# Decay products later, output units block by block, and the sample rows' state products one token at a time among the u blocks of a hybrid decoder layer

## Chip, cores, metric

The kernel runs on the 8 cores of one Trainium2 chip. Each core works for itself on its part of the tokens and keeps a copy of all weights; nothing is exchanged between cores. The metric is the device time in microseconds of the slowest core.

## What is computed

One layer of a hybrid decoder, for 4 sequences of 2048 new tokens and for 128 running sequences with one token each (the sample rows). Cut to what matters:

```python
def _layer(x, ...):
    h = _rmsnorm(x, norm_pre_mix)
    proj = h @ w_in                        # q, k, v | gate | a, b | u
    qkv = silu(conv4(qkv_in)); q, k = l2norm(q), l2norm(k)
    beta = sigmoid(b_in); g = -exp(a_log) * softplus(a_in + dt_bias)
    o_a, s_new = core(q, k, v, g, beta, s0)        # gated delta rule
    o_a = _rmsnorm(o_a, norm_gdn_out) * silu(gate)
    pooled = trailing_mean(u, windows 2, 4, 8, 16) - u
    o_b = einsum(pooled, w_pool) * pool_scale
    mix = concatenate([o_a, o_b]) @ w_out
    x = x + _rmsnorm(mix, norm_post_mix)
    hm = _rmsnorm(x, norm_pre_mlp)
    ff = square(relu(hm @ w_up)) @ w_down
    return x + _rmsnorm(ff, norm_post_mlp), s_new, ...
```

For the prompt, `core` is the chunked form (chunks of 128 tokens here, with a triangular inverse by six doublings). For a sample row it is one step: the state S (128 x 128 per head, 8 heads) is multiplied with k and q, a correction is formed, and S gets a rank-one update. d_model is 2048, the feed-forward width 8192.

## The kernel before

**Tiling.** A core has half a sequence as its own 1024 tokens and 16 sample rows, together 1040 columns. If its half is the second, the first half (the prefix) is needed for the running state, so k and v are also computed for 1024 prefix tokens. Everything is held transposed: features on the 128 partitions, tokens along the free dimension. hT holds the normed prefix tokens at first (view hTp) and the mixed output later (view mixT, 16 channels of 128 features: 0 to 7 are filled by the gate blocks and the delta rule, 8 to 15 by the pooling). arena2 holds the normed own tokens (hTm) and later the squares and the feed-forward's hidden units. Columns are worked in three blocks of about 347 (`BLK`).

**Weights.** They come in units of 2048 x 256 (1 MB in bf16, cast on the way by GpSimd's DMA queue), four buffers `wbuf` in turn; a unit is loaded once the unit four before it is used up.

**Stage 1, the projections.** `tables()` lists blocks k = 0, 1, ... (`fb`), each 16 products of 128 x 128 weights with one column block, done in four quarters q: conv blocks for the prefix (0 to 47; the first 24 go column block by column block over four units), conv and gate blocks for the own tokens (48 to 143), 24 u blocks with the pooling products between (144 to 192), and then small blocks of one instruction group each, listed in `ONE`: "sn" (norms of the sample rows' q and k), "sp" (their pooling product), "gd" (their decays), "qk", four "r1" (the state products, 4 tokens x 8 heads each, L723), "os" (their output norm). A conv block goes: ScalarE copies the product out of PSUM (L1386), VectorE adds three shifted products (L999), ScalarE takes the tanh (L1389), VectorE multiplies (L985), SP writes the result to DRAM.
Beside the blocks run two lanes, one per half of the heads (hh = 0, 1): the chunked delta rule of 16 chunks each, a sequence of some 30 small steps per chunk (`lane_items`), most of which are 4 products of 128 x 128 (L835 and neighbours), then an eviction by VectorE (L1168) or ScalarE (L1463, L1465).
`schedule()` writes the one order in which every engine's queue carries all this: it counts an assumed time t, issues a lane step when its assumed inputs are due (`DEPS`), and a quarter of a block otherwise. Further items hang on a block and quarter: "N" (norm of prefix token group g) and "NM" (of own token group g), in the steps 0 (ScalarE squares, L1327), 1 (TensorE sums, L655; ScalarE's logarithm L1339 and exponential) and 2 (VectorE scales: sixteen L958 for N, one L962 for NM after a multiplication by GpSimd, L1653); "AB" (the products with the a and b columns for the decays, L668); "SC", "SG" (decay constants); and "S", the sample rows' steps. Each engine runs through the list in order, so what stands ahead of an item must be done first.
Before, AB of a group follows its norm directly: on TensorE `ab()` waits for n_h, VectorE's scaling of that group, and the first one waits for both wab and wpl (`w_c` at 32). The r1 blocks stand after the last u block; each needs 4 tokens' states (2 MB) in SS, which lies in arena2 where hTm was.

**Stage 2, output, feed-forward.** 8 output units, each 2 feature blocks by 3 column blocks; ScalarE evicts each product twice (copy and square), TensorE adds up the squares (`out_ss`, L895). Then for each column block: VectorE's `ms`, ScalarE's `rsqrt`, `mid_scale` (sixteen L1228), GpSimd's addition of the residual (L1666), ScalarE's square (L1515), TensorE's sum (`mid_ss`, L912), and `mid_h` (sixteen L1238), which gives the up products' input. Then up and down products in 8 groups (L869), and the last norm.

## Time and profile before

| | us |
|---|---|
| median of 3 runs | 2366.64 (2364.41 to 2393.77) |
| device time of the profiled execution | 2365.15 |
| its span, slowest core | 2363.5 |
| spans of the 8 cores | 2349.8 to 2363.5 |
| TensorE (PE) busy, matmuls | 1914.0 (81%) |
| TensorE weight loads | 1282.7 (54%) |
| VectorE (DVE) busy | 1115.8 (47%) |
| ScalarE (ACT) busy | 710.2 (30%) |
| GpSimd (POOL) busy | 595.5 (25%) |

The busy times are of one core, the slowest. A share of the span is a mean over stages: projections and delta rule lie before 1214 us, output products from 1214 to 1336, the middle normalization to about 1418, the feed-forward to the end. "<-" names the instruction whose end released the waiting engine. The granted clock is 1.0 at 2.4 GHz and 0.5 at 1.2 GHz.

### The profile page before, as it was taken

How to read it: one execution, taken by the hardware profiler on the slowest of the kernel's cores; microseconds unless marked ns; L12 is line 12 of the kernel's file. 1: busy time of each engine (PE TensorE's matmuls, PEld its weight loads, DVE VectorE, ACT ScalarE, POOL GpSimd, SP SyncE). 2: the span in 40 equal slices, each digit the busy share in tenths (PEclk: the TensorE clock that was granted, in tenths of full speed). 3: DMA queues.
4: the chain of work that ended last, by engine and by line, in shares of the span. 5: the costliest groups of instructions: out<-in, count | busy, mean ns of one | idle time of the engine just before them, and what ended most of it. 6: DMA issues, size and time to landing. Idle time of an engine off the chain costs nothing.

```text
span 2363.5 us, 41575 instructions; the slowest of 8 cores (2349.8 to 2363.5 us)
## 1 busy us (share of the span) xinstructions
PE 1914.0 (81%) x14370; PEld 1282.7 (54%) x14370; DVE 1115.8 (47%) x2089; ACT 710.2 (30%) x1475; POOL 595.5 (25%) x660
## 2 busy tenths in 40 slices
PE   1665557788787778775979759999999999999994
PEld 1333335555555555443956436666666666666662
DVE  2555556677747775675110373333333323232357
ACT  1433455665445553443123322101001010101021
POOL 1003443644155535452100250202020202010011
PEclk9787779999999999997569879999999999999997
DMA  9224322113333233124213477454545454444636
GB/s 200 66 57 106 85 50 59 32 37 68 74 62 67 51 73 61 32 50 124 83 46 72 96 179 157 90 108 90 108 92 110 96 112 94 98 81 72 146 73 179
DMA packets 142264, 208.76 MB, mean 88 GB/s; under 512 B 47696, under 2 KB 122704, under 8 KB 127184
## 3 DMA queue, kind: packets, MB, share of 16 engines
q0 software_dynamic: 15584, 105.45, 25.2%
q1 hardware_dynamic: 126480, 100.65, 15.1%
q8 instruction: 125, 2.05, 0.4%
q14 instruction: 75, 0.61, 0.1%
HBM read 274.56 MB, written 38.27 MB: 132 GB/s over the span
## 4 chain that ended last, share of the span: by engine, by line
PE 62%; DVE 16%; issue 9%; ACT 6%; DMA 4%; POOL 2%; DVEq 1%; ACTq 0%; SPq 0%; POOLq 0%
PE pb L869 42%; PE pb L737 8%; PE pb L835 4%; DVE arena L999 4%; PE pb L723 2%; DMA wpl<-w_pool 2%; DVE arena L1168 2%; DVE arena L1228 1%; DVE arena L1292 1%; DVE arena L1017 1%; PE pb L771 1%; DVE hT L1238 1%; DVE hT L958 1%; DVE arena L985 1%; ACT arena L1389 1%
## 5 line engine op out<-in xcount | busy, mean ns | idle before, releaser
L869 PE MATMUL pb<-hT,wbuf 128*128 128x347 bf16 (+1 forms) x3840 | 577.3, 313 | 28.3 <-DVE hT L1238 26.9
L869 PEld LDWEIGHTS pb<-hT,wbuf 128*128 128x128 bf16 x3840 | 377.9, 98 | 224.5 <-issue 29.5
L869 PE MATMUL pb<-arena,wbuf 128*128 128x347 bf16 (+1 forms) x3072 | 468.3, 313 | 0.0
L869 PEld LDWEIGHTS pb<-arena,wbuf 128*128 128x128 bf16 x3072 | 300.3, 98 | 155.7
L737 PE MATMUL pb<-arena,wbuf 128*128 128x350 bf16 (+5 forms) x1920 | 336.4, 319 | 28.7 <-DVE arena L999 22.3
L1509 ACT ACTIVATE arena<-pb 128x347 bf16<-128x347 f32 (+1 forms) x192 | 88.2, 459 | 698.7 <-PE pb L869 698.7
L835 PE MATMUL pb<-arena 128*128 128x128 bf16 x2176 | 191.3, 231 | 107.9 <-DVE arena L1168 60.9
L1268 DVE TENSOR_TENSOR arena<-arena,pb 128x347 f32<-128x347 f32 (+1 forms) x336 | 172.3, 516 | 207.8 <-PE pb L869 207.8
L999 DVE SCALAR_TENSOR_TENSOR arena<-pb,pvh,arena 128x347 f32<-128x347 f32 (+3 forms) x360 | 205.2, 570 | 102.9 <-ACT arena L1386 83.1
L737 PEld LDWEIGHTS pb<-arena,wbuf 128*128 128x128 bf16 x1920 | 178.9, 99 | 121.7 <-issue 41.3
L835 PEld LDWEIGHTS pb<-arena 128*128 128x128 bf16 x2176 | 150.2, 104 | 169.3 <-issue 152.2
L1256 DVE TENSOR_TENSOR arena<-arena 128x347 bf16<-128x347 bf16 (+1 forms) x192 | 68.6, 363 | 356.1 <-ACT arena L1509 356.1
L1548 POOL DMA_DIRECT2D wbuf<-w_units x68 | 39.4, 580 | 669.3 <-PE pb L869 419.0
L1168 DVE TENSOR_TENSOR arena<-pb,arena 128x512 bf16<-128x512 f32 x192 | 131.7, 686 | 127.0 <-PE pb L835 121.6
L1463 ACT ACTIVATE arena<-pb 128x512 bf16<-128x512 f32 x192 | 114.7, 597 | 167.0 <-PE pb L835 165.7
L737 PE MATMUL pb<-hT,wbuf 128*128 128x344 bf16 (+1 forms) x768 | 154.7, 363 | 10.5 <-DVE arena L999 10.5
L985 DVE SCALAR_TENSOR_TENSOR arena<-arena 128x347 bf16<-128x347 f32 (+3 forms) x120 | 103.1, 859 | 121.9 <-ACT arena L1389 107.2
L1548 POOL DMA_DIRECT2D wbuf<-w_dunits x32 | 17.3, 540 | 402.6 <-PE pb L869 402.6
L737 PEld LDWEIGHTS pb<-hT,wbuf 128*128 128x128 bf16 x768 | 82.7, 112 | 61.8 <-issue 11.8
L1465 ACT ACTIVATE arena<-pb 128x512 bf16<-128x512 f32 x160 | 95.6, 598 | 37.8 <-PE pb L835 37.3
L1389 ACT ACTIVATE arena<-arena 128x347 f32<-128x347 f32 (+3 forms) x120 | 58.4, 487 | 115.5 <-DVE arena L999 115.1
L1386 ACT ACTIVATE arena<-pb,pvh 128x347 f32<-128x347 f32 (+3 forms) x120 | 64.6, 538 | 69.0 <-PE pb L737 69.0
(229 smaller groups left out, 1958.5 us busy)
## 6 DMA issues: line engine op xcount, KB each, us to landing
wbuf<-w_units POOLq DMA_DIRECT2D x68, 1024.0 KB, 8.4
wbuf<-w_dunits POOLq DMA_DIRECT2D x32, 1024.0 KB, 8.2
arena<-xm SPq DMA_DIRECT2D x8, 1040.0 KB, 5.6
arena<-xp SPq DMA_DIRECT2D x8, 1024.0 KB, 14.8
arena<-st_gdn SPq DMA_DIRECT2D x16, 512.0 KB, 4.2
o_gdn_s<-arena SPq DMA_DIRECT2D x16, 512.0 KB, 3.7
arena<-xr SPq DMA_DIRECT2D x16, 347.0 KB, 3.3
y_mid<-arena SPq DMA_DIRECT2D x2, 2776.0 KB, 16.4
```

Of the source, the lines that this page charges most:

```text
L737: ins = e.matmul(out=bk[:, 0:s["w"]], lhsT=wbuf[s["unit"] % 4][:, kc * 256 + s["j"] * 128:kc * 256 + (s["j"] + 1) * 128], rhs=src[:, kc, s ...
L835: ins = e.matmul(out=o4[h], lhsT=lt[:, h, :], rhs=rh[:, h, :], start=True, stop=True)
L869: ins = e.matmul(out=pb[b["pb"]][:, 0:n], lhsT=wbuf[s["unit"] % 4][:, kc * cols + s["j"] * 128:kc * cols + (s["j"] + 1) * 128], rhs=src[:, ...
L985: e.scalar_tensor_tensor(out=fo[cv % 2][:, 0:n], in0=th[v % 2][:, 0:n], scalar=1.0, in1=acc[v % 2][:, 0:n], op0=ALU.add, op1=ALU.mult).the ...
L999: e.scalar_tensor_tensor(out=acc[v % 2][:, 0:n], in0=bk[:, jj:jj + n], scalar=pvh[:, c:c + 1], in1=acc[v % 2][:, 0:n], op0=ALU.mult, op1=A ...
L1168: e.tensor_tensor(out=Tt[hh][1 - l % 2], in0=v4(t), in1=Tt[hh][l % 2], op=ALU.add).then_inc(gd[hh], 1)
L1256: e.tensor_tensor(out=uv, in0=uv, in1=uv, op=ALU.mult).then_inc(f_sq, 1)
L1268: e.tensor_tensor(out=dv, in0=dv, in1=pb[b["pb"]][:, 0:n], op=ALU.add).then_inc(f_dn, 1)
L1389: e.activation(out=th[v % 2][:, 0:n], in_=acc[v % 2][:, 0:n], func=AF.Tanh).then_inc(f_t, 1)
L1463: e.activation(out=Lm[hh][1 - int(nm[1]) % 2], in_=v4(t), func=AF.Copy).then_inc(ga[hh], 1)
L1465: e.activation(out=LTm[hh][1 - int(nm[1]) % 2], in_=v4(t), func=AF.Copy).then_inc(ga[hh], 1)
L1509: e.activation(out=blk(upT[s["G"] % 2], s["fc"], s["b"]), in_=pb[b["pb"]][:, 0:BLK[s["b"]][1]], func=AF.Relu).then_inc(f_re, 1)
```

## The change

1. **Decay products.** AB of the prefix groups moves from behind each norm to block 14 (groups 0 to 5) and block 17 (6, 7); SC to block 18, SG to 20. For the own tokens AB of group g - 1 is issued after the norm step of group g, a quarter earlier than the scaling. The first products wait for wab alone; wpl, stT are loaded at block 26.
2. **Prefix norms 3 to 7** are scaled as the own tokens' are: one multiplication by GpSimd, then one by VectorE, in place of sixteen by VectorE.
3. **Sample rows.** sn, gd, qk go among the last gate blocks; 16 r1 blocks of one token each (8 heads) stand after the u blocks 1 to 16, os after the 20th; only sp stays behind the last. The states (512 KB each, two buffers) lie in channels 12 to 15 of mixT, spw in channels 8 and 9, which no pooling product has written yet. The small tensors move from poolT to brsT. The pooling step is split in three, with a semaphore of its own.
4. **Output units** 0 to 3 go as before; 4 to 7 go column block by column block. The middle steps of a column block are issued during the output products of the next ones, on all engines; up units' loads are issued between GpSimd's additions.

The core of the diff:

```diff
     def gate_units(hh):
...
+                    if hh and n == 5:
+                        block(None, "sn", 1, 0, 0, 0)
+                    if hh and n == 9:
+                        block(None, "gd", 1, 0, 0, 0)
+                        block(None, "qk", 1, 0, 0, 0)
...
                 block(w, "u", 1, u * 2 + j, j, b)
-                if (u, j, b) == (0, 1, 1):
-                    block(None, "sn", 1, 0, 0, 0)
+                if 1 <= nu <= 16:
+                    block(None, "r1", 1, nu - 1, 0, 0)
+                if nu == 20:
+                    block(None, "os", 1, 0, 0, 0)
...
-    for kind, n in (("sp", 1), ("gd", 1), ("qk", 1), ("r1", 4), ("os", 1)):
-        for i in range(n):
-            block(None, kind, 1, i, 0, 0)
+    block(None, "sp", 1, 0, 0, 0)
...
+    wo = [unit("out", base["out"] + n8) for n8 in range(8)]
+    for n8, j, b in ([(n8, j, b) for n8 in range(4) for j in H2 for b in range(3)] +
+                     [(n8, j, b) for b in range(3) for n8 in range(4, 8) for j in H2]):
...
-        norm_at[25 + 2 * g, 3] = [("NM", g, 2), ("AB", 1, g)]
-    norm_at[25 + 14, 3] += [("AB", 1, 8), ("SC", 1), ("SCS", 0), ("SG", 1)]
+        norm_at[25 + 2 * g, 3] = [("NM", g, 2)]
+        if g:
+            norm_at[25 + 2 * g, 2] = [("AB", 1, g - 1)]
+    norm_at[41, 0] = [("AB", 1, 7), ("AB", 1, 8), ("SC", 1), ("SCS", 0)]
+    norm_at[42, 0] = [("SG", 1)]
...
-    pre[14] = [("N", 7, 2), ("AB", 0, 7), ("NH",)]
-    pre[16] = [("SC", 0), ("SG", 0)]
+    pre[14] = [("N", 7, 2), ("NH",)] + [("AB", 0, c) for c in range(6)]
+    pre[17] = [("AB", 0, 6), ("AB", 0, 7)]
+    pre[18] = [("SC", 0)]
+    pre[20] = [("SG", 0)]
...
-        t += 0.62 if nq == 4 and fk < nf else (9.0 if fk < nf and kinds[fk] == "r1" else 0.35)
+        t += 0.62 if nq == 4 and fk < nf else (1.8 if fk < nf and kinds[fk] == "r1" else 0.35)
...
+        SS = [hT32[:, q:q + 1024].rearrange("p (h e) -> p h e", e=128) for q in (6240, 7280)]
+        spw = hT32[:, 4160:4992]
...
                 if half == 0 and c == 0:
-                    e.wait_ge(w_c, 32)
+                    e.wait_ge(w_c, 16)
...
-                        for tl in range(4):
-                            for h in range(8):
-                                n_ = tl * 8 + h
-                                ins = e.matmul(out=bk[:, n_ * 2:n_ * 2 + 2], lhsT=SS[i % 2][:, n_, :], rhs=kq2[:, h, i * 4 + tl, :], start=True, stop=True)
+                        for h in range(8):
+                            ins = e.matmul(out=bk[:, h * 2:h * 2 + 2], lhsT=SS[i % 2][:, h, :], rhs=kq2[:, h, i, :], start=True, stop=True)
...
+                if b and f < 10:
+                    out_ss(b - 1, f + 6)
...
+                if (b, f) == (2, 9):
+                    mid_ss(0)
...
-                if i == 1:
+                if i == 4:
                     mid_ss(1)
-                if i == 8:
+                if i == 10:
                     mid_ss(2)
...
+                elif half == 0:
+                    e.wait_ge(n_gx, i - 2)
+                    ins = e.tensor_tensor(out=hTp[:, :, 3 + 128 * g:131 + 128 * g], in0=xpb[g % 3],
+                                          in1=pvec[:, PV_PREMIX:PV_PREMIX + 16].unsqueeze(2).to_broadcast([128, 16, 128]), op=ALU.mult)
...
             mid_scale(0)
+            mid_h(0)
             mid_scale(1)
-            mid_h(0)
             mid_scale(2)
...
+                if b == 1 and f == 10:
+                    rsqrt(0, MS[0])
+                if b == 1 and f > 10:
+                    for p in ((0,), (1, 2), (3,), (4, 5), (6, 7))[f - 11]:
+                        x1_sq(0, p)
+                if (b, f) == (2, 10):
+                    rsqrt(0, MH[0])
+                if (b, f) == (2, 14):
+                    rsqrt(1, MS[1])
...
+            for p in range(4):
+                x1_sq(1, p)
+            rsqrt(2, MS[2])
+            for p in range(4, 8):
+                relu(UP[p - 4])
+                x1_sq(1, p)
+            rsqrt(1, MH[1])
+            for p in range(8):
+                if p < 6:
+                    relu(UP[4 + p])
+                x1_sq(2, p)
+            rsqrt(2, MH[2])
...
-            e.dma_start(out=wpl[:], in_=w_pool.ap().rearrange("g (c p) d -> p g c d", p=128)).then_inc(w_c, 16)
             for it in ORDER:
                 if it[0] == "F":
                     k, q = it[1], it[2]
+                    if (k, q) == (26, 0):
+                        e.dma_start(out=wpl[:], in_=w_pool.ap().rearrange("g (c p) d -> p g c d", p=128)).then_inc(w_c, 16)
...
+                    if it[0] == "N" and g >= 3:
+                        e.wait_ge(n_rs, g + 1)
+                        e.tensor_tensor(out=xpb[g % 3], in0=xpb[g % 3], in1=nrs[g % 3][:, 0:128].unsqueeze(1).to_broadcast([128, 16, 128]),
+                                        op=ALU.mult).then_inc(n_gx, 1)
...
-                    if it[1] - 1 in KR1[0:2] and it[2] == 0:
-                        q = KR1.index(it[1] - 1) + 2
+                    if it[1] - 1 in KR1[0:14] and it[2] == 0:
+                        t = KR1.index(it[1] - 1) + 2
                         e.wait_ge(f_mm, it[1])
...
+                        e.dma_start(out=SS[t % 2], in_=st_gdn.ap()[t].rearrange("h d e -> d h e")).then_inc(r_d[t % 2], 16)
```

## Rows read from the trace of the kernel before

**Rows 1.** The page's slices: TensorE's busy tenths in 40 slices of 59 us.

```profile
PE   1665557788787778775979759999999999999994
```

**Rows 2.** The waits of TensorE over the whole span: total us, times, longest.

```profile
PE pb L668 <- DVE arena L962: 39.2, 8, 9.3
PE pb L668 <- DVE hT L958: 36.6, 5, 8.3
PE pb L668 <- DMA wpl<-w_pool: 30.5, 1, 30.5
```

**Rows 3.** Stretches: length, busy PE, PEld, DVE, ACT, POOL (count), clock, DMA share, GB/s.

```profile
203.00:360.00 157.00, 82.37 (x745) 57.06 (x745) 86.13 (x105) 74.11 (x111) 66.29 (x44) 0.74 0.25 68
...
450.00:620.00 170.00, 138.27 (x1358) 94.81 (x1359) 125.91 (x234) 103.84 (x209) 74.91 (x91) 0.98 0.24 51
...
932.00:1101.00 169.00, 119.67 (x1031) 78.95 (x1028) 117.86 (x192) 71.57 (x173) 79.06 (x93) 0.92 0.22 40
...
1101.00:1214.00 113.00, 85.94 (x512) 75.82 (x512) 27.36 (x71) 24.32 (x62) 13.60 (x18) 0.53 0.37 106
...
1214.00:1336.00 122.00, 121.61 (x807) 79.88 (x808) 0.00 (x0) 38.13 (x94) 3.81 (x7) 0.98 0.37 70
...
1336.00:1418.00 82.00, 38.72 (x208) 21.11 (x206) 68.11 (x86) 26.09 (x44) 47.23 (x25) 0.69 0.69 172
```

**Rows 4.** The groups of instructions in the tail, 1101 to 1214 us: the state products.

```profile
L723 PE MATMUL pb<-arena 128*128 128x2 f32 x256 | 53.8, 347 | 0.0
```

**Rows 5.** VectorE's timeline: start, duration, instructions merged, wait before.

```profile
24.48 8.49 DVE L958 SCALAR_TENSOR_TENSOR hT<-arena,pvec_sb 128x128 bf16<-128x128 f32 x32 [4.11 <-ACT arena L1341]
...
110.51 0.51 DVE L985 SCALAR_TENSOR_TENSOR arena<-arena 128x342 bf16<-128x342 f32 x1
...
222.30 2.78 DVE L985 SCALAR_TENSOR_TENSOR arena<-arena 128x341 bf16<-128x341 f32 x1 [6.28 <-ACT arena L1389]
...
247.49 2.32 DVE L962 TENSOR_TENSOR arena<-arena,pvec_sb 128x2080 bf16<-128x2080 f32 x1
...
1339.14 35.17 DVE L1228 SCALAR_TENSOR_TENSOR arena<-arena,pvec_sb,brsT 128x347 f32<-128x347 f32 x32 [0.42 <-ACT brsT L1494]
...
1383.95 7.91 DVE L1228 SCALAR_TENSOR_TENSOR arena<-arena,pvec_sb,brsT 128x346 f32<-128x346 f32 x16
...
1396.45 14.33 DVE L1238 SCALAR_TENSOR_TENSOR hT<-arena,pvec_sb,brsT 128x347 bf16<-128x347 f32 x16 [1.27 <-ACT brsT L1494]
```

**Rows 6.** The DMA issues of short windows and of the whole span: us to landing.

```profile
wbuf<-w_units POOLq DMA_DIRECT2D x1, 1024.0 KB, 19.2
...
wbuf<-w_units POOLq DMA_DIRECT2D x2, 1024.0 KB, 40.3
...
arena<-st_gdn SPq DMA_DIRECT2D x16, 512.0 KB, 4.2
```

**Rows 7.** TensorE's timeline, around its longest waits.

```profile
56.51 1.43 PE L668 MATMUL pb<-wab,hT 128*128 128x16 bf16 x48 [30.52 <-DMA wpl<-w_pool]
...
57.80 9.51 PE L737 MATMUL pb<-hT,wbuf 128*128 128x345 bf16 x48
...
1384.42 7.76 PE L869 MATMUL pb<-hT,wbuf 128*128 128x347 bf16 x32 [24.54 <-DVE hT L1238]
```

**Rows 8.** ScalarE's timeline in the start.

```profile
62.67 0.55 ACT L1386 ACTIVATE arena<-pb,pvh 128x342 f32<-128x342 f32 x1 [35.81 <-PE pb L737]
...
65.32 1.28 ACT L1389 ACT_TABLE_LOAD   x1 [2.11 <-DVE arena L999]
...
67.01 1.89 ACT L1327 ACTIVATE arena<-arena 128x2048 bf16<-128x2048 f32 x1
...
115.06 0.55 ACT L1386 ACTIVATE arena<-pb,pvh 128x341 f32<-128x341 f32 x1 [1.61 <-PE pb L737]
...
163.69 0.53 ACT L1386 ACTIVATE arena<-pb,pvh 128x341 f32<-128x341 f32 x1
```

**Rows 9.** GpSimd's timeline: the multiplication of an own-token group.

```profile
220.48 4.22 POOL L1653 TENSOR_TENSOR arena<-arena 128x2080 f32<-128x2080 f32 x1
```

More of the change, by code:

```diff
@@ L914, in mid_ss, with out_ss @@
                 ins.then_inc(z_ss, 1)
-            mid_ss(0)
+            def out_ss(b, f):
+                c0, n = BLK[b]
+                e.wait_ge(o_ev, 2 * (OI[f, b] + 1))
+                ins = e.matmul(out=pb[5 + b][:, 0:n], lhsT=onesb[:], rhs=osq[:, f, c0:c0 + n], start=(f == 0), stop=(f == 15))
+                if f == 15:
+                    ins.then_inc(o_ss, 1)
+            for s in OUT:
+                b, f = s["b"], s["f"]
+                ff(s, mixT, 16, 256)
+                if f < 8:
+                    if b == 2 and f >= 2:
+                        for x in range(3):
+                            out_ss(x, f - 2)
+                    continue
+                if b and f < 10:
+                    out_ss(b - 1, f + 6)
+                if f == 8:
+                    out_ss(b, 6)
+                elif f == 9:
+                    out_ss(b, 7)
+                else:
+                    out_ss(b, f - 2)
+                if (b, f) == (2, 9):
+                    mid_ss(0)
+            out_ss(2, 14)
+            out_ss(2, 15)
             for i, s in enumerate(UP[:24]):
```

180 lines of the change are left out of this document (84 added, 96 removed).

## The prediction, made before the changed kernel was run

> **What bounds the kernel now.** I read the page's slices first, then TensorE's waits, then the stretches between its long waits. The profiled execution spans 2363.5 us on its slowest core; the device time of that execution was 2365.15 us and the median of the runs shown is 2366.64, so a saving read from the trace can be taken off the median as it is. In the slices [rows 1] one sees TensorE full from about 1420 to 2300 us; there is nothing to win there, and the change does not touch it. The waits [rows 2] name what is left in front: one of 30.5 us for the pooling weights, and 36.6 and 39.2 us in which the decay products (L668) wait for VectorE's scaling. The stretches [rows 3] give four places: the start (to 203 us), the own-token norms (203 to 360), the u blocks with the tail (932 to 1214), and the middle (1336 to 1418). In the tail TensorE is busy 85.94 of 113 us, but at a granted clock of 0.53, nearly the 1.2 GHz level, and 53.8 us of it are the state products of L723 [rows 4].
>
> **The start.** The scaled tokens of the first three groups are ready at 24.48 + 8.49 = 32.97 us [rows 5], the first 1 MB unit, issued at 5.3, landed 19.2 us later at 24.5 [rows 6], but TensorE idles 30.52 us for wpl and begins at 56.51 us with three decay products, and at 57.8 with block 0 [rows 7]. After the change the first product wants unit 0 and three groups only: it starts near 33.2 us, 24.6 us earlier. The third and fourth units, issued at 6.3 and 6.8, land 35.5 and 45.1 us later (mean 40.3 [rows 6]), at 42 and 52; blocks 4 and 6 come to them at about 60 and 72 us, so they hold nothing up.
> Then the pace. ScalarE's copies of blocks 0 and 8 start at 62.67 and 115.06 us [rows 8], 52.4 us for 8 blocks, with the norms of groups 3 to 5 between. I rebuild it without the waits of the decay products. A block is a copy of 0.5, VectorE's three accumulations with hand-off 2.1, and a tanh of 0.5 us: 3.1 us. A norm adds a square of 1.89, two table loads of 1.28 (to the logarithm and back) and 0.7 for logarithm and exponential: 5.2 [rows 8]. Eight blocks and three norms with the first tanh's load are 24.8 + 15.6 + 1.3 = 42 us, and about 4 us more where a scaling stands in front of a block's accumulations: 46, that is 6 less. Blocks 8 to 16 lie 48.6 us apart (115.06 and 163.69), with two norms and some 5 us of gate constants (SC, SG); 8 x 3.3 + 2 x 5.2 = 37, so 11.6 less, of which the 5 come back at blocks 18 to 20. 24.6 + 6 + 11.6 - 5 = 37; I take 35.
> The new scaling of groups 3 to 7 is the doubtful step. VectorE gives up sixteen instructions of together 4.3 us (32 in 8.49 [rows 5]) for one of 2.32, but GpSimd first multiplies for 4.22 us [rows 9], and while it does, VectorE's L985, 0.51 us long elsewhere, takes 2.78 [rows 5]: it begins at 222.30 and ends as the multiplication from 220.48 does. So the two exclude each other. 4.2 + 2.3 = 6.5 us where they meet fully, 2.2 more than now; 2.0 less where they don't. In the sequence above the multiplication falls mostly into the accumulations, which read PSUM, so I take no loss. The Trainium skill has this rule in "SBUF — State Buffer", section Who interferes with whom: a VectorE instruction with two SBUF inputs contends with a GpSimd instruction that reads SBUF; the trace agrees (2.78 against 0.51 us), and taken fully it makes these five norms dearer, rival C. Bounds of the start: 24.6 - 5 x 2.2 = 14, and 24.6 + 36.6, every wait of L668 gone, = 61. 35 is nearer what I counted from the copies' own chain.
>
> **The own-token norms.** The decay products of a group move behind the next group's norm. TensorE waits 39.2 us for them, 8 times, up to 9.3 [rows 2]. No engine is full from 203 to 360 us (82, 86, 74 and 66 of 157 [rows 3]): it is a chain of hand-offs, and what TensorE does not wait for here it partly waits for a block later, at VectorE's accumulations. Bounds 0 and 39; half, 20 us. wpl and stT are now issued at block 26 on GpSimd's and SP's queues, spw at block 100, where the DMA share is 0.25 and less: hidden behind the stream. Without that cover about 5 us, the time by which wpl landed behind the last unit.
>
> **u blocks and tail.** 932 to 1214 us are 282. TensorE is busy 119.7 us in the u blocks and 85.9 in the tail [rows 3]. L723's 256 instructions take 53.8 us at about half clock [rows 4]; at full clock they are 27, 1.7 us for each of 16 tokens. The other 32 us of the tail become about 19. Together 119.7 + 27 + 19 = 166 us of work. Among the u blocks TensorE's share is 119.7/169 = 0.71; in a stretch where both lanes feed it, 138.3/170 = 0.81 (450 to 620 us). 166/0.71 = 234, 166/0.81 = 205. More independent work stands in the queue, so something between: 227 us, 55 less. What remains behind the last u block is VectorE's chain for it and the end of the second lane.
> The bounds. Below: if the second lane is the chain that ends the stage and each token's product only stands in front of it, 53.8 us leave and 27 come back: 27. Above: 282 - 205 = 77. Queued behind a token's product are the lane's products; the product waits for its state of 512 KB, which lands in 4.2 us in the median of 16 such loads [rows 6], and the order gives it two block pitches of 169/24 = 7 us each: hidden. SP issues 16 loads of 512 KB in place of 4 of 2 MB, each behind the product that frees its buffer; the lane loads queued after them have their conditions met long before. VectorE gets the sample rows' small instructions, now in the tail, where it has 71 in 27.36 us [rows 3]; more than half of the 71 are theirs and they are the short ones, my estimate is 10 us. They go into queues 70% busy (117.86 of 169): I charge 5, bounds 0 and 10. While a one-instruction block follows each u block, VectorE does the u block's pieces in one burst of 2 to 4 us and the lane waits for it; that is inside the 227.
>
> **The middle.** Outputs end at about 1336 us; TensorE is clear at 1418: 82 us with 9 block products and three sums in them, about 28 us of work at full clock, so 53 are lost: 24.54 waiting for L1238 [rows 7], the rest waiting for squares and half clock (0.69 in the mean [rows 3]). The chain is VectorE with GpSimd: scaling takes 35.17 us for two blocks (17.6 each, because L1228 and GpSimd's addition exclude each other), 7.91 alone; L1238, of the same size, takes 14.33 under GpSimd's additions, and 8 alone by L1228's row [rows 5].
> After: let T be the start of block 1 of the last four output units; a product is 16 x 0.15 = 2.4 us (807 in 121.61 [rows 3]), eight of them 18.9. Block 0's sum is there at T+6, its scaling runs T+8.5 to T+26.5, the squares end at T+28.5. ScalarE, waiting for additions between evictions, and the sum at product (2, 9) stop TensorE about 5 us. Outputs end at T+47; L1238 of block 0 is done at T+42.5, so up products of block 0 follow without a gap. Scaling block 1 begins at T+44, since its rsqrt stands behind output (2, 14); 17.6 us, then 26.8 for scaling block 2 and L1238 of block 1, as 1383.95 to 1410.8 now: T+89. TensorE has done up block 0 at T+74, 5 us of waiting for squares included, and waits 15 us more. Up block 1 ends at T+109, block 2 follows at once. Now that point is T+135 (outputs start 84 us ahead of T and last 122; 82 to clear; 16.5 for the 7 products still missing). 26 us; I take 25. Bounds: 53 if nothing of the loss remains, 8 if scaling block 2 costs another 17.6 before L1238.
>
> **The sum.** 35 + 20 + 55 + 25 - 5 = 130 us, and 2367 - 130 = 2237. The extremes, 14 + 0 + 27 + 8 - 10 = 39 and 61 + 39 + 77 + 53 = 230, won't fall together.
>
> **The rivals.** A, 51%: as summed, 2237 (its own range 2210 to 2262).
> B, 20%: the second lane stays the chain of the u blocks. For it: all engines but none fully are busy there. Against it: TensorE idles 29%. 27 instead of 55: 2265.
> C, 15%: GpSimd's lock, with the table loads, sets the pace of the first 360 us, and the removed waits only change names. For it: 2.78 against 0.51 us [rows 5]. Against it: the accumulations, most of VectorE's work there, read PSUM. First term 14 and second 0 to 5: 2237 + 21 + 17 = 2275. (The skill's rule named above is this case.)
> D, 9%: the filling works better than half: 77 in the third term, 30 in the second: 2205.
> E, 5%: no gain, or slower, because the states can't be delivered one at a time. Each product would have to stall 130/16 = 8.1 us, so a state would have to land in 14 + 8 = 22 us; from there on the time is 2367 and more. For it: in the full first 60 us even the first unit took 19.2 us [rows 6]. Against it: 4.2 us in the median, and a DMA share of 0.22 among the u blocks.
>
> **Range and chances.** 2195 to 2290 us holds A, B, most of C and of D, and leaves out E and C together with B (2303). About 2% (47 us) is what a measurement of this kernel can tell from no change. Faster by more: 0.95; within: 0.03; slower: 0.02.
>
> **What would show it.** The first L737 product near 33 us and no wait for wpl; the copy of block 16 near 125 us; no wait L668 <- L962; GpSimd's new multiplication without an L985 longer than now; L723 spread over the u blocks, at a granted clock of 0.9 or more, with no wait for st_gdn; 225 us from the first u block to the first output product; outputs to up products without a gap, then one wait for L1238 of 15 us. Waits of L723 for DMA, lane waits grown by 25 us, or a first stretch as long as now would make it wrong.

## The result, and the profile after

The changed kernel takes 2248.42 us (median, 2243.0 to 2422.16) against 2366.13 for the kernel before, a ratio of 0.947 (95% interval 0.940 to 0.955); a second measurement with other runs of both gave 0.951 (0.948 to 0.953). The 2422.16 is an execution in which the cores of one die had a lower granted clock (0.86 in place of 0.94), and the ratios leave such executions out. The change makes the kernel about 118 us faster; 130 were forecast. The profiled spans differ by 122.0 us (2363.5 and 2241.5).

First TensorE's slices of the page, 40 of 56 us, which answer to [rows 1], and TensorE's waits over the whole span, which answer to [rows 2].

```profile
PE   3666587887887778877599789999999999999994
```

```profile
PE pb L852 <- DVE arena L1202: 71.3, 58, 6.2
PE pb L673 <- ACT arena L1360: 37.6, 10, 11.0
PE pb L754 <- DVE arena L1032: 34.1, 33, 3.0
...
PE pb L914 <- ACT hT L1534: 15.1, 9, 4.7
...
PE pb L754 <- DVE hT L987: 7.1, 1, 7.1
PE pb L754 <- DVE hT L991: 6.5, 1, 6.5
```

All three waits of [rows 2] are gone: no decay product waits, and none for wpl. What leads the list now was there before: the lanes' waits for VectorE's evictions (L1202, 71.3 us in place of 60.9), the norm's own sum waiting for ScalarE's squares (L673, 37.6 in place of 21.2), and the blocks waiting for the accumulations (L1032, 34.1 in place of 32.8). New are the two single waits of a block for scaled tokens (L987, L991), 13.6 us together. Next the stretches that answer to [rows 3]: length, busy PE, PEld, DVE, ACT, POOL, clock, DMA share, GB/s.

```profile
880.00:1052.00 172.00, 138.22 (x1213) 102.25 (x1212) 91.68 (x175) 66.91 (x161) 76.22 (x90) 0.86 0.34 81
1052.00:1116.00 64.00, 36.39 (x313) 22.65 (x312) 39.90 (x87) 27.78 (x72) 15.72 (x19) 0.88 0.23 50
1116.00:1198.00 82.00, 82.00 (x540) 53.54 (x539) 0.00 (x0) 25.20 (x63) 2.22 (x4) 0.97 0.32 65
1198.00:1280.00 82.00, 68.52 (x439) 42.83 (x436) 61.57 (x85) 31.93 (x65) 29.88 (x21) 0.94 0.72 155
```

The tail of 113 us at a granted clock of 0.53 is no more: 14 us lie between the last pooling sum (1102 us) and the first output product (1116). In the last row VectorE's scaling runs beside 68.5 us of TensorE's work, where [rows 3] had 38.7 of 82.

The time went stage by stage. I read it from ScalarE's timeline, at the same piece of work in both traces: the copies of projection blocks 0, 8, 16, 24 and 48, the tanh of gate block 12 (the first of the last twelve), the first piece of u block 0, the first eviction of an output block, and the relu of up block 24. The first rows of after are here; those of before are in [rows 8], or were read in the same way.

```profile
39.05 0.55 ACT L1419 ACTIVATE arena<-pb,pvh 128x342 f32<-128x342 f32 x1 [11.13 <-PE pb L754]
...
84.81 0.55 ACT L1419 ACTIVATE arena<-pb,pvh 128x341 f32<-128x341 f32 x1 [1.23 <-PE pb L754]
...
122.59 0.53 ACT L1419 ACTIVATE arena<-pb,pvh 128x341 f32<-128x341 f32 x1
...
160.53 0.53 ACT L1419 ACTIVATE arena<-pb,pvh 128x342 f32<-128x342 f32 x1
...
335.57 0.53 ACT L1419 ACTIVATE arena<-pb,pvh 128x347 f32<-128x347 f32 x1
...
818.24 0.44 ACT L1429 ACTIVATE arena<-pb 128x347 f32<-128x347 f32 x1
...
879.45 0.47 ACT L1453 ACTIVATE arena<-pb 128x362 f32<-128x362 f32 x1 [1.99 <-PE pb L754]
...
1120.78 0.46 ACT L1540 ACTIVATE arena<-pb 128x347 f32<-128x347 f32 x1 [9.30 <-PE pb L886]
...
1333.51 0.46 ACT L1554 ACTIVATE arena<-pb 128x347 bf16<-128x347 f32 x1 [4.59 <-PE pb L886]
```

| up to | before | after | earlier by | gained here | forecast |
|---|---|---|---|---|---|
| copy 0 | 62.67 | 39.05 | 23.6 | | |
| copy 16 | 163.69 | 122.59 | 41.1 | | |
| copy 24 | 203.02 | 160.53 | 42.5 | 42.5 | 35 |
| copy 48 | 408.32 | 335.57 | 72.8 | 30.3 | 20 |
| gate block 12 | 884.46 | 818.24 | 66.2 | -6.5 | |
| u block 0 | 933.72 | 879.45 | 54.3 | -12.0 | -5 |
| first output | 1219.29 | 1120.78 | 98.5 | 44.2 | 55 |
| relu 24 | 1455.29 | 1333.51 | 121.8 | 23.3 | 25 |

Two cautions. Up to gate block 12 the cores of one execution lie up to 13 us apart, so a difference of 5 us between two traces is nothing there. And a loss larger than the forecast, and in another place than it, stands in the row of u block 0: the last twelve gate blocks take 61.2 us in place of 49.3.

### The profile page after: what moved, and what is told of

Read it like the earlier page. It is cut to its first block, busy times and chain, and to the rows that moved or that the text cites. A ratio compares the mean times of both kernels' runs of the same rounds, so it can differ in the third digit from the quotient of the medians.

```text
span 2241.5 us, 41589 instructions; the slowest of 8 cores (2226.2 to 2241.5 us)
## 1 busy us (share of the span) xinstructions
PE 1885.2 (84%) x14370; PEld 1258.2 (56%) x14370; DVE 1090.3 (49%) x2026; ACT 712.5 (32%) x1477; POOL 609.3 (27%) x665
## 4 chain that ended last, share of the span: by engine, by line
PE 61%; DVE 13%; issue 10%; ACT 7%; DMA 6%; POOL 3%; DVEq 1%; ACTq 0%; SPq 0%; POOLq 0%
PE pb L886 42%; PE pb L754 8%; PE pb L852 4%; DVE arena L1032 4%; DMA arena<-xr 2%; DVE arena L1202 2%; DVE arena L1325 1%; DVE arena L1050 1%; DVE arena L1018 1%; PE pb L788 1%; ACT arena L1422 1%; DVE arena L1264 1%; DMA arena<-xp 1%; DMA sc_vT<-arena 1%; DMA sc_kT<-arena 1%
## 5 line engine op out<-in xcount | busy, mean ns | idle before, releaser
L754 PE MATMUL pb<-arena,wbuf 128*128 128x350 bf16 (+5 forms) x1920 | 347.4, 325 | 34.8 <-DVE arena L1032 24.8
L852 PE MATMUL pb<-arena 128*128 128x128 bf16 x2176 | 189.7, 230 | 111.2 <-DVE arena L1202 71.3
L754 PEld LDWEIGHTS pb<-arena,wbuf 128*128 128x128 bf16 x1920 | 182.3, 101 | 133.4 <-issue 50.9
L852 PEld LDWEIGHTS pb<-arena 128*128 128x128 bf16 x2176 | 150.2, 103 | 170.9 <-issue 153.3
L1032 DVE SCALAR_TENSOR_TENSOR arena<-pb,pvh,arena 128x347 f32<-128x347 f32 (+3 forms) x360 | 204.9, 569 | 51.2 <-ACT arena L1419 32.1
L1202 DVE TENSOR_TENSOR arena<-pb,arena 128x512 bf16<-128x512 f32 x192 | 131.5, 686 | 100.9 <-PE pb L852 92.3
L754 PE MATMUL pb<-hT,wbuf 128*128 128x344 bf16 (+1 forms) x768 | 145.5, 345 | 23.0 <-DVE arena L1032 9.3
L1018 DVE SCALAR_TENSOR_TENSOR arena<-arena 128x347 bf16<-128x347 f32 (+3 forms) x120 | 105.8, 881 | 102.0 <-ACT arena L1422 89.9
```

Source lines behind the costliest of these rows:

```text
L754: ins = e.matmul(out=bk[:, 0:s["w"]], lhsT=wbuf[s["unit"] % 4][:, kc * 256 + s["j"] * 128:kc * 256 + (s["j"] + 1) * 128], rhs=src[:, kc, s ...
L852: ins = e.matmul(out=o4[h], lhsT=lt[:, h, :], rhs=rh[:, h, :], start=True, stop=True)
L1018: e.scalar_tensor_tensor(out=fo[cv % 2][:, 0:n], in0=th[v % 2][:, 0:n], scalar=1.0, in1=acc[v % 2][:, 0:n], op0=ALU.add, op1=ALU.mult).the ...
L1032: e.scalar_tensor_tensor(out=acc[v % 2][:, 0:n], in0=bk[:, jj:jj + n], scalar=pvh[:, c:c + 1], in1=acc[v % 2][:, 0:n], op0=ALU.mult, op1=A ...
L1202: e.tensor_tensor(out=Tt[hh][1 - l % 2], in0=v4(t), in1=Tt[hh][l % 2], op=ALU.add).then_inc(gd[hh], 1)
```

## The experiments

The runs below were timed in four groups, each beside its own runs of the kernel before. I compare ratios, since that kernel's median went from 2369.4 to 2373.0 between the groups; the mark for all of them is the changed kernel's 0.9507. The time of an edit is the difference of two ratios times 2370 us, known to about 7 to 10 us, or 5 for the one on the kernel before.

**The changed kernel again.** Its expectation:

> The changed kernel unaltered, beside the kernel before on the same chip, as the measure for the others. Every theory expects 2243 us, 122 less than before, with the landmarks of its first profile: first block product at 34.2 us, ScalarE's first output eviction at 1121, relu 24 at 1334.

2248.02 us, ratio 0.9507 (0.9483 to 0.9531).

**The start: the pooling weights.** The kernel before, with this alone:

```diff
                 if half == 0 and c == 0:
-                    e.wait_ge(w_c, 32)
+                    e.wait_ge(w_c, 16)
...
+                    if (k, q) == (26, 0):
+                        e.dma_start(out=wpl[:], in_=w_pool.ap().rearrange("g (c p) d -> p g c d", p=128)).then_inc(w_c, 16)
```

> The kernel before with one thing of the change: the decay products wait for their own small weights alone, and the pooling weights are loaded at block 26 and waited for at the first pooling product. Theory 1 (the 30.5 us wait for the pooling weights was the start of the whole chain): the first block product comes at 33 us instead of 57.8, copy 0 of ScalarE 24 us earlier, copy 24 still 22 to 25 us earlier, total 2366 - 24 = 2342. Theory 2 (VectorE's scaling of the later groups is what block 8 and on wait for, and units 2 to 4 land at 42 to 52 us): the start is 24 us earlier, but the waits of the decay products grow; copy 24 is 5 to 12 us earlier, total 2354 to 2361.

2345.73 us, ratio 0.9909 (0.9889 to 0.9928), 22 us faster. TensorE's timeline there: start, duration, instructions merged, wait before.

```profile
28.39 0.58 PE L668 MATMUL pb<-wab,hT 128*128 128x16 bf16 x16 [2.52 <-DVE hT L960]
32.59 0.58 PE L668 MATMUL pb<-wab,hT 128*128 128x16 bf16 x16 [3.62 <-DVE hT L960]
33.02 7.25 PE L739 MATMUL pb<-hT,wbuf 128*128 128x345 bf16 x29
```

The first block product comes at 33.02 us in place of 57.8 [rows 7]; copy 24 is 21.5 us earlier, gate block 12 23.1, relu 24 20.2. The wait was the head of the chain (theory 1), and 22 of the 24.8 us by which the first product moved stay to the end. Units 2 to 4 held nothing up.

**The start: the decay products of the prefix.** The changed kernel with the list of norms as before:

```diff
-    pre[14] = [("N", 7, 2), ("NH",)] + [("AB", 0, c) for c in range(6)]
-    pre[17] = [("AB", 0, 6), ("AB", 0, 7)]
-    pre[18] = [("SC", 0)]
-    pre[20] = [("SG", 0)]
...
+    pre[4] = [("N", 3, 2), ("N", 4, 0), ("AB", 0, 3)]
...
+    pre[14] = [("N", 7, 2), ("AB", 0, 7), ("NH",)]
+    pre[16] = [("SC", 0), ("SG", 0)]
```

> The changed kernel with the decay products of the prefix tokens and their constants back where they were, each behind the norm of its own group. Theory 1 (of the 42 us that the start gave, 23 are the wait for the pooling weights and the other 18 to 21 these waits): copy 24 of ScalarE at 180 us instead of 162, total 2248 + 18 = 2266, and a wait of the decay products for VectorE's scaling of 20 to 37 us. Theory 2 (VectorE's accumulations and the table loads set the pace there): total 2248 to 2253.

2271.38 us, ratio 0.9581 (0.955 to 0.9611): 0.0074 x 2370 = 17.5 us slower. Copy 24 is at 176 to 182 us on the eight cores in place of 159 to 163, and the wait is back; here TensorE's waits from 35 to 180 us in this kernel, where L684 is the decay product and L672 the norm's sum, and then the sum's wait from 35 to 160 us in the changed kernel:

```profile
PE pb L684 <- DVE hT L990: 37.1, 5, 8.7
...
PE pb L672 <- ACT arena L1359: 6.1, 3, 3.9
```

```profile
PE pb L673 <- ACT arena L1360: 20.5, 6, 5.5
```

This is theory 1. A wait of 37.1 us costs 17.5, a bit under half of it. When it goes, 14 us of the rest turn up as longer waits of the norms' sums for the squares, and 6.2 as the one wait of a block for scaled tokens.

**The own-token norms.** The same for the own tokens:

```diff
-        norm_at[25 + 2 * g, 3] = [("NM", g, 2)]
-        if g:
-            norm_at[25 + 2 * g, 2] = [("AB", 1, g - 1)]
...
+        norm_at[25 + 2 * g, 3] = [("NM", g, 2), ("AB", 1, g)]
+    norm_at[25 + 14, 3] += [("AB", 1, 8), ("SC", 1), ("SCS", 0), ("SG", 1)]
```

> The changed kernel with the decay products of the own tokens, and their constants, back where they were: directly behind the norm of their own group. Theory 1 (these waits stood on the chain, and the 30 us that copy 24 to gate 0 lost are theirs): the wait of the decay products for VectorE's scaling comes back with 35 to 39 us, copy 24 to gate 0 takes 443 us instead of 415, total 2243 + 28 = 2271. Theory 2 (the norms' chain on VectorE, ScalarE and GpSimd sets the pace, the decay products only showed it): total 2243 to 2250, the other waits shrink as this one grows.

2272.42 us, ratio 0.9604 (0.9587 to 0.962): 23 us slower. TensorE's waits from 160 to 340 us (L682 is the decay product):

```profile
PE pb L682 <- DVE arena L992: 39.7, 8, 9.3
```

Copies 24 to 36 take 122 us, as before (123.8), where the changed kernel takes 98 to 102. By theory 1, 23 of the 39.7 us of this wait stood on the chain; copies 24 to 48 are 28 us longer in the mean of the eight cores (203.2 and 175.1 us), so it may be more.

**Who scales: VectorE alone.** Two kernels: the prefix groups 3 to 7 by VectorE alone again, then all sixteen groups.

```diff
-                if i < 3:
+                if half == 0:
                     e.wait_ge(n_rs, i + 1)
                     for kc in range(16):
...
-                    if it[0] == "N" and g >= 3:
-                        e.wait_ge(n_rs, g + 1)
-                        e.tensor_tensor(out=xpb[g % 3], in0=xpb[g % 3], in1=nrs[g % 3][:, 0:128].unsqueeze(1).to_broadcast([128, 16, 128]),
-                                        op=ALU.mult).then_inc(n_gx, 1)
```

> The changed kernel with the scaling of the prefix groups 3 to 7 by VectorE alone again, sixteen instructions in place of one, and without GpSimd's multiplication ahead of it. Theory 1 (GpSimd's part costs about what it spares): 2243 with 3 us to either side; VectorE's waits of 2.3 us for GpSimd at five places go, and five scalings last 4.3 us instead of 2.3. Rival C of the prediction (GpSimd's lock sets the pace): 5 x 2.2 = 11 us faster, 2232, and the accumulations next to the scalings shorter. Rival: VectorE is the bound of the start, then it is 5 x 2.0 = 10 us slower, 2253.

> The changed kernel with VectorE alone scaling all sixteen groups, the own tokens' too; GpSimd multiplies none. In the changed kernel L1018 takes 1.34 us in the mean between 203 and 360 us, 21 times, and 0.5 us elsewhere: 17 us that VectorE stands while GpSimd multiplies. Eight scalings get dearer, 16 x 0.27 = 4.3 us in place of 2.3, 16 us together. Theory 1 (VectorE's time is the chain there, lock and work alike): within 5 us of the version with only the prefix groups so, 2239, and L1018's line at 0.5 to 0.6 us. Theory 2 (rival C: the lock sets the pace and VectorE's own work has room): 10 to 17 us faster than that, 2222 to 2229. Theory 3 (neither is on the chain, the squares and table loads of ScalarE are): 2239, with the waits of the norm sums as before and copy 24 to gate 0 unchanged.

The first kernel: 2238.76 us, ratio 0.9461 (0.9444 to 0.9477), 0.0046 or about 11 us under the changed kernel, with intervals that just don't meet. The second kernel: 2246.12 us, 0.9479 (0.9459 to 0.9499), not told apart from either. VectorE's waits from 35 to 160 us show what went; this row is of the changed kernel, and the first kernel has no such row:

```profile
DVE hT L991 <- POOL arena L1703: 10.0, 5, 2.3
```

So VectorE waits 2.0 us for each of GpSimd's five multiplications, a price that the forecast did not have, and saves 2.0 us on each scaling. The lock was not met: L1018 stays 0.51 us next to them. The landmarks don't say where 11 us would come from: copies 8 to 16 take 37.8 us in both kernels, and copy 24 is within the cores' scatter. In the mean of the eight cores the two profiled executions differ by 3.6 us (2233.7 and 2230.1). That this edit of the change costs a little is measured; its path is not.

With the own tokens the lock is real. VectorE's groups from 203 to 360 us, in the changed kernel and (renumbered, L1015) in the one where GpSimd multiplies nothing:

```profile
L1018 DVE SCALAR_TENSOR_TENSOR arena<-arena 128x341 bf16<-128x341 f32 (+2 forms) x20 | 27.1, 1355 | 29.3 <-ACT arena L1422 28.9 <-issue 0.3
```

```profile
L992 DVE SCALAR_TENSOR_TENSOR arena<-arena,pvec_sb 128x130 bf16<-128x130 f32 x80 | 26.0, 402 | 0.0
...
L1015 DVE SCALAR_TENSOR_TENSOR arena<-arena 128x341 bf16<-128x341 f32 (+2 forms) x21 | 15.7, 750 | 28.1 <-ACT arena L1417 28.1
```

1.36 us falls to 0.75, 20 x 0.6 = 12 us in this stretch, and the five scalings rise from 11.6 to 26.0, 14 us. The two nearly cancel in VectorE's time, as theory 1 said, though the line came to 0.75 us where it expected 0.5 to 0.6, and a scaling in sixteen parts comes to 5.2 us there and not 4.3. Copies 24 to 48 take 170.6 us in the mean of the eight cores, against 173.7 with the prefix groups alone scaled so: without the lock and with the added work the stretch is 3 us shorter. An unchanged total would also come out if neither stood on the chain (theory 3); these runs don't part the two.

**The state products: work or place.** First the work taken away: one matmul per token in place of eight. The kernel leaves out the products of seven heads, so its sample rows are not the layer's.

```diff
-                        for h in range(8):
-                            ins = e.matmul(out=bk[:, h * 2:h * 2 + 2], lhsT=SS[i % 2][:, h, :], rhs=kq2[:, h, i, :], start=True, stop=True)
+                        ins = e.matmul(out=bk[:, 0:16].rearrange("p (h a) -> p h a", a=2), lhsT=SS[i % 2][:, 0, :], rhs=kq2[:, :, i, :], start=True, stop=True)
```

> The changed kernel, where each token's state product multiplies with the state of one head in place of eight, one matmul of 16 columns instead of eight of 2 (the other seven heads' products of the sample rows are left out). 16 x 7/8 x 1.9 = 26 us less work on TensorE between the u blocks, everything else as it was. Rival B of the prediction (the second lane is a chain, and each product stands in front of it): 24 to 26 us faster, 2223. Forecast A (the products fill idle time): 0 to 10 us faster, 2238 to 2248.

2253.63 us, ratio 0.9498 (0.9463 to 0.9534): no difference. The same stretch of core 0, from 876 to 1117 us, in the changed kernel and then in this one:

```profile
876.00:1048.00 172.00, 139.24 (x1212) 102.86 (x1210) 91.22 (x174) 66.62 (x160) 76.45 (x90) 0.85 0.33 81
1048.00:1117.00 69.00, 41.38 (x331) 25.22 (x330) 40.30 (x88) 28.27 (x73) 15.76 (x20) 0.86 0.26 62
```

```profile
876.00:1048.00 172.00, 116.87 (x1006) 79.50 (x1004) 92.35 (x177) 67.45 (x162) 76.47 (x90) 0.88 0.36 81
1048.00:1117.00 69.00, 42.36 (x315) 25.48 (x315) 39.40 (x84) 27.90 (x72) 15.72 (x19) 0.80 0.27 62
```

TensorE is busy 21 us less, and from u block 0 to the first output it is 240.8 us against 241.6 (in the mean of the eight cores 242.1 against 241.4). Rival B's price, 24 to 26 us for products that stand in front of the lane, is refuted: they cost nothing where they are.

Then the place. All sixteen tokens behind the last u block, the buffers where they were before the change:

```diff
-                if 1 <= nu <= 16:
-                    block(None, "r1", 1, nu - 1, 0, 0)
-                if nu == 20:
-                    block(None, "os", 1, 0, 0, 0)
...
     block(None, "sp", 1, 0, 0, 0)
+    for i in range(16):
+        block(None, "r1", 1, i, 0, 0)
+    block(None, "os", 1, 0, 0, 0)
...
```

> The changed kernel with its sixteen state products, still token by token from two buffers of 512 KB, all behind the last u block again; the other work of the tail stays where the change put it. Forecast A (between the u blocks they cost next to nothing): the u blocks take 5 us less, the tail 16 x 3.4 at half clock = 54 more: 2248 + 49 = 2297. Rival B (they stand in front of the lane either way): the u blocks take 27 us less, the tail 54 more, 2275. A third way: with two buffers each product in the tail waits for its state, 4 to 5 us each beside 3.4, then the tail is 65 to 80 us longer, 2310 and more.

2280.76 us, ratio 0.961 (0.9588 to 0.9633): 24 us slower, nearest to the 2275 of B, but not by B's mechanism; from u block 0 to the first output it is 29 us more in the mean of the eight cores (270.3 and 241.4). The tail, 1032 to 1150 us on core 3, with the products' own group under it:

```profile
1032.00:1150.00 118.00, 91.94 (x588) 81.34 (x585) 43.50 (x93) 31.00 (x80) 24.71 (x29) 0.58 0.38 104
```

```profile
L741 PE MATMUL pb<-brsT,arena 128*128 128x2 f32 x256 | 54.9, 345 | 0.0
```

In the changed kernel the same 256 take 30.5 us, 250 ns apiece (total us, mean ns):

```profile
L740 PE MATMUL pb<-brsT,hT 128*128 128x2 f32 x256 | 30.5, 250 | 0.1
```

On core 0 the u blocks take 158.6 us from the first to the last (216.6 in the changed kernel's first profile), and from there to the first output it is 113.3 us (24.7). 58 us come off the u blocks although the products removed cost nothing there. The list in which the planner issues the work says why. I counted the second lane's steps in it between the first piece of u block 0 and the last u block: 149 before the change, 199 after it, 149 in this kernel. Per step: 159.2/149 = 1.07 us, 216.6/199 = 1.09 us, 158.6/149 = 1.06 us. The planner books each token's product at 1.8 us, puts 50 more lane steps beside them, and the lane goes at the same pace with the products between its steps or without them. The 24 u blocks with their VectorE work are the same in all three, so they don't set this time either.

Last, half of the contraction of each u block left out:

```diff
-                for kc in range(4 * q, 4 * q + 4):
+                for kc in (range(4 * q, 4 * q + 4) if s["kind"] != "u" else range(4 * q, 4 * q + 2)):
```

> The changed kernel, where each u block multiplies half of its contraction (8 of 16 pieces; u and what depends on it are not the reference's). 24 x 8 x 0.15 = 29 us less work on TensorE between the first u block and the outputs. Theory 1 (from the last gate block on the second lane is a chain of 1.08 us a step: 149 steps in 159 us before, 199 in 217 after, 149 in 159 with the states in the tail): the stretch from u 0 to the first output stays within 6 us of 241, total 2242 to 2248. Theory 2 (the forecast's: TensorE's work over a filling share of 0.75 to 0.8): 29 to 37 us shorter, total 2213 to 2219.

2245.85 us, ratio 0.9466 (0.9447 to 0.9486); u 0 to the first output 237.0 to 242.5 us on the eight cores, where theory 2 wanted 204 to 212. By itself it proves less than one_head: the work left out was 29 us at full clock, but the clock fell to 0.73 from 0.85, and TensorE is still busy 175 us of 240 (180.6 of 241).

```profile
878.00:1044.00 166.00, 131.12 (x1041) 100.52 (x1041) 90.22 (x170) 64.60 (x155) 76.43 (x90) 0.73 0.34 84
```

**The lost 12 us in the gate blocks.** The sample rows' small blocks moved on, between the first u blocks:

```diff
-                    if hh and n == 5:
-                        block(None, "sn", 1, 0, 0, 0)
-                    if hh and n == 9:
-                        block(None, "gd", 1, 0, 0, 0)
-                        block(None, "qk", 1, 0, 0, 0)
...
+                if nu == 0:
+                    block(None, "sn", 1, 0, 0, 0)
+                if nu == 3:
+                    block(None, "gd", 1, 0, 0, 0)
+                    block(None, "qk", 1, 0, 0, 0)
+                if 4 <= nu <= 19:
+                    block(None, "r1", 1, nu - 4, 0, 0)
...
```

The state products stand three u blocks later with this edit.

> The changed kernel with the sample rows' norm, gate and query-key blocks moved out of the last twelve gate blocks to between the first four u blocks, and the state products three blocks later (blocks 4 to 19). Theory 1 (these blocks and the two table loads made the last twelve gate blocks 12 us longer, 61 against 49): they take 49 to 52 us again, the u blocks, which have room, 0 to 5 more, total 2238 to 2243. Theory 2 (the lost time goes with the blocks): the gates get 10 us shorter and the u blocks 10 longer, 2248. Theory 3 (the gates are longer for another reason): they stay at 58 to 61 us.

2252.19 us, ratio 0.9496 (0.9473 to 0.9518): no difference. Gate block 12 to u block 0 takes 50.9 us on core 0, and u 0 to the first output 252.4: theory 2. Together they are 303 us, and 302.5 in the changed kernel. The 11 or 12 us go with the blocks: three more of them and two more table loads beside the lane, wherever they stand. Counted as above, the lane has 207 steps from the first to the last u block there, in 236.2 us on core 0: 1.14 us a step in place of 1.07.

Little of it is work. This is the stretch of the last twelve gate blocks in the kernel before, and then in the changed one (length, busy PE, PEld, DVE, ACT, POOL, clock, DMA share, GB/s):

```profile
884.00:934.00 50.00, 42.71 (x354) 28.36 (x355) 25.07 (x45) 19.66 (x52) 30.44 (x37) 0.97 0.33 64
```

```profile
818.00:880.00 62.00, 47.38 (x361) 30.84 (x362) 27.25 (x58) 23.13 (x56) 29.28 (x37) 0.92 0.33 69
```

In a stretch that is 12 us longer, VectorE is busy 2.2 us more, ScalarE 3.5, and TensorE 4.7 at a lower clock, with 7 instructions more. Most of the 12 us is waiting, as each engine keeps to its order. Here VectorE in the changed kernel, with the first instructions of such a group between two lane steps:

```profile
849.59 0.69 DVE L1202 TENSOR_TENSOR arena<-pb,arena 128x512 bf16<-128x512 f32 x1 [1.78 <-PE pb L785]
850.20 0.15 DVE L1165 COPY sml<-pb 128x8 f32<-128x8 f32 x1
850.27 0.41 DVE L1098 TENSOR_TENSOR smp<-smp,stmp 128x256 f32<-128x256 f32 x1
850.79 0.23 DVE L1100 TENSOR_SCALAR smp<-smp 128x128 f32<-128x128 f32 x1
```

And one of the two table loads: ScalarE loads the table for the gate's tanh, VectorE waits for that tanh, the lane's eviction (L1202) stands behind it in VectorE's queue, and TensorE's next lane step (L852) waits for the eviction.

```profile
852.52 1.28 ACT L1429 ACT_TABLE_LOAD   x1
```

```profile
854.37 0.52 DVE L1037 SCALAR_TENSOR_TENSOR hT<-arena,pb 128x346 bf16<-128x346 f32 x1 [2.49 <-ACT arena L1429]
```

```profile
855.64 0.38 PE L852 MATMUL pb<-arena 128*128 128x128 bf16 x4 [2.36 <-DVE arena L1202]
```

How the 12 us divide among the three blocks and the two loads no run shows.

**The middle undone**: order of the output units, the sums, the scaling and ScalarE's order as before.

```diff
-    for n8, j, b in ([(n8, j, b) for n8 in range(4) for j in H2 for b in range(3)] +
-                     [(n8, j, b) for b in range(3) for n8 in range(4, 8) for j in H2]):
+    for n8 in range(8):
...
+            for b in range(3):
+                e.wait_ge(o_ss, b + 1)
+                ms(b)
             mid_scale(0)
-            mid_h(0)
             mid_scale(1)
+            mid_h(0)
             mid_scale(2)
```

> The changed kernel with the middle as it was: output units one after the other, all three block scalings behind the last output product, the up products behind them. Theory 1 (the middle gave 25 us by itself, none of it from the u blocks before it): first output eviction at 1117 to 1121 as in the changed kernel, from there to relu 24 236 us in place of 212, total 2248 + 24 = 2272. Rival (part of the gain in the middle comes from the DMA queues being emptier after the moved state loads): 2248 + 10 to 18, the wait for L1238's line less than 24.5 us.

2270.33 us, ratio 0.9587 (0.9571 to 0.9603), 19 to 22 us slower. On core 0 it is 236.0 us from the first output to relu 24 (212.3 in the changed kernel's second profile), the very 236.0 of before. TensorE's waits from 1220 to 1360 us:

```profile
PE pb L886 <- DVE hT L1260: 28.0, 2, 24.4
```

24.4 us is the wait of [rows 7], unchanged by anything ahead of it. So theory 1 holds: the middle's gain is its own.

**Two edits together**: VectorE alone for the prefix groups, and the sample rows' blocks between the u blocks, both diffs above.

> The changed kernel with two of the edits together: the prefix groups scaled by VectorE alone, and the sample rows' norm, gate and query-key blocks between the first four u blocks. The changed kernel has a ratio of 0.9507 to the kernel before, the two edits alone 0.9461 and 0.9496. Theory 1 (the first saves 5 to 9 us, the second only shifts 11 us from the gate blocks to the u blocks): ratio 0.945 to 0.948, 5 to 10 us below the changed kernel; the last twelve gate blocks 48.5 us, u 0 to the first output 252. Theory 2 (both differences are scatter): 0.950 to 0.952.

2241.96 us, ratio 0.9450 (0.9428 to 0.9473): 5.5% under the kernel before, and 6 us by medians (13 by ratios) under the changed one. It is not told apart from the first edit alone (0.9461). On core 5 gate block 12 to u block 0 takes 50.9 us and u 0 to the first output 250.3, near what was expected. Beside the kernel with the second edit alone (0.9496) it shows what VectorE's scaling of the prefix groups gives, again 0.0046, as measured without that edit (0.9507 and 0.9461).

## Why the prediction came out, point by point

The parts undone one at a time cost 22 (pooling weights, measured on the kernel before), 17.5 (prefix products), 23 (own-token products), 24 (states) and 19 us (middle), 106 together of 118; the intervals are some 5 to 9 us for each. Read from the stages of the traces, in means over the eight cores, the same five are 22.7, 19.1, 28.1, 28.9 and 23.3 us. One gain no run undid: with the states in the tail it is still 15 us less from u block 0 to the first output than before the change (270.3 and 285.6), which goes with the other work that left the tail or was split there, and 11 to 12 of these come back as the loss in the last gate blocks.

- **The start, 35.** First product forecast at 33.2, measured 34.18, and 33.02 in the kernel with that edit alone. Copy 8: 30.3 us earlier, forecast 24.6 + 6. Copy 16: 41.1 earlier, forecast 42.2, at 122.59 (125 was written). The pace worked out from ScalarE's and VectorE's hand-offs, 8 x 3.3 + 2 x 5.2 = 37 us for blocks 8 to 16, was 37.8. (The pace there takes 3.3 us for a block where the paragraph before it worked out 3.1, and gives no reason.) The step that missed is "of which the 5 come back at blocks 18 to 20": they didn't (42.5, not 37). Blocks 16 to 24 take 37.9 us with the constants among them, where they took 39.3 without; why they cost nothing there is not shown.
- **GpSimd's multiplication, "so I take no loss".** Mis-sized. The lock was not met, as argued, but the five waits of 2.0 us for GpSimd were left out of the step. They only balance the 2.0 us that each scaling saves, though; the edit undone is 0.0046 faster, measured twice, and where these 11 us lie stays open.
- **The own-token norms, "half, 20 us".** 23 by the experiment, 30.3 in the traces (28 in the experiment's). The argument (not all of a wait stands on the chain) is what the runs show: 23 of 39.7, and 17.5 of 37.1 in the prefix.
- **The u blocks and the tail, 55.** 44.2. Here the mechanism failed, not only the size. The step is "166/0.71 = 234, 166/0.81 = 205 ... something between": it takes TensorE's work and a filling share. The runs show that the work does not set the time (21 us less of it changed nothing). The second lane does, at 1.07 us a step. In that measure 199 x 1.07 = 213 us lead to the last u block, and 216.6 were measured. The count does not give the end: the last 11 steps, with what follows them, take 24.7 us and not 12, so that all 210 steps would give 225 us where 241.3 were measured. That is also the forecast's figure for the stage, which it had by another road. Rival B had the right chain with a wrong price: the products stand in front of no one. States of 512 KB landed in 4.1 us in the median and no product waited for one, so E was out.
- **The clock.** Forecast "0.9 or more" for the products between the u blocks; 0.86 in the stretch. Each of the sixteen products takes 1.9 us instead of 1.7, and it doesn't matter.
- **The sample rows' VectorE work, 5 of 0 to 10.** 12.0, in the last gate blocks and not among the u blocks, and it goes where the blocks go. The step "I charge 5" priced VectorE's busy time, and of that only 2.2 us came to these blocks; it left out the two table loads and the waits of one engine for the other beside the lane, which are most of the 12.
- **The middle, 25.** 23.3. The schedule held closely. With T = 1197.84, the start of block 1 of the last four units: scaling 0 from T+9.9 to T+27.1 (forecast 8.5 to 26.5), outputs end at T+46.4 (47), the scaled block 0 at T+42.5 (42.5), scaling 1 from T+44.5 (44), up block 0 done at T+79 (74), up block 1 at T+112 (109). The same point before the change is written as T+135, but the forecast's own terms (122 - 84 + 82 + 16.5) give 136.5. TensorE:

```profile
1244.25 11.96 PE L886 MATMUL pb<-hT,wbuf 128*128 128x347 bf16 x80
1256.05 1.35 PE L914 MATMUL pb<-hT,onesb 128*128 128x347 bf16 x8
1262.06 0.74 PE L914 MATMUL pb<-hT,onesb 128*128 128x347 bf16 x2 [4.66 <-ACT hT L1534]
...
1280.06 7.28 PE L886 MATMUL pb<-hT,wbuf 128*128 128x347 bf16 x48 [2.96 <-DVE hT L1274]
```

The up products follow without a gap, but "then one wait of 15 us" is 2.96. Scaling 1 and 2 took 13.1 us each and not 17.6, as GpSimd waited for the loads of x between its additions (2.3, 5.3 and 12.8 us at the longest), so VectorE had less of the lock; the time went to the sums in place of it, 15.1 us of waits for squares, where 5 were booked:

```profile
1242.34 13.07 DVE L1264 SCALAR_TENSOR_TENSOR arena<-arena,pvec_sb,brsT 128x347 f32<-128x347 f32 x16 [1.61 <-ACT brsT L1527]
```

- **Rival C.** Its lock is at work, but in the own-token stretch only, where what it costs is nearly balanced by what it spares. The Trainium skill, "SBUF — State Buffer", section Who interferes with whom, calls the port pair shared by VectorE and GpSimd an exclusive lock; the trace agrees (L1018 1.36 us beside GpSimd's multiplications, 0.75 with them gone, 0.51 in the start).

That the sum came within 12 us owes something to luck: the start and the norms gave 18 us more than forecast, the tail, the sample rows and the middle with the 6.5 us between copy 48 and gate block 12 together 26 less.

## What to carry to other kernels

Where no engine is full, look for the one sequence of dependent steps and count its steps. With the pace measured in the kernel before, the count came within 2% of the time from the first to the last u block for two other orders of the work, and the expectation for u_half, made from it, held; TensorE's work over a filling share did not. The count missed the end of the stage by half, and by 6% the kernel with the sample rows' blocks among the steps (gates_free). TensorE's work laid between such steps cost nothing here. Small blocks that pass between ScalarE, VectorE and TensorE cost more than their busy time there, 12 us for 2.2 on VectorE and 3.5 on ScalarE. Of a wait that is taken away in the middle of a chain expect about half (17.5 of 37.1, 23 of 39.7), as the rest is waited for elsewhere; the one at the head of the kernel gave 22 of 30.5.

## What was not expected of the hardware

Taking work from TensorE can leave its busy time where it was. With 29 us less for it between the u blocks, its granted clock fell from 0.85 to 0.73, between the 1.2 and 2.4 GHz levels, and it was busy 175 us in place of 180.6. Where eight small matmuls per token were made one, the clock stayed (0.88 and 0.80 against 0.85 and 0.86), and the busy time fell by 21 us. And the same 256 small fp32 matmuls take 30.5 us among other work, at a clock of 0.86, and 54 to 55 in a tail, at a clock of 0.53 to 0.58: the tail was dear because of how it was laid, not only because of what was in it.
